# Query projections of a PEER mixer as three single-pass products of split weights and tokens

**Trace summary.** The page is one execution under the profiler, slowest core; times in us unless marked ns, Lnnn a source line. Parts: engine busy times, 40 slices in busy tenths (PEclk is TensorE's granted clock), DMA queues, the critical chain, the costliest instruction groups (busy, mean ns, idle before and its releaser), DMA issues.

```text
span 2567.7 us, 37060 instructions
## 1 busy us (share of the span) xinstructions
PE 2111.3 (82%) x13801; PEld 1536.5 (60%) x13801; DVE 1201.5 (47%) x3472; ACT 632.5 (25%) x959; POOL 939.8 (37%) x844
## 2 busy tenths in 40 slices
PE   8897899999998666666678788999999996666666
PEld 3553579999997333333346234799999983333332
DVE  2432369914333433576256942699223333333332
ACT  1421114454553000000024341144545540000000
POOL 0001006970002565666203130059720015655654
PEclk9668999999999888888786899999999998888877
DMA  5415324454446999999801141434545459999997
GB/s 214 174 54 189 132 106 142 154 166 163 165 165 218 327 340 338 347 345 342 291 14 42 51 126 33 140 107 152 165 161 166 166 184 329 341 336 347 331 336 284
DMA packets 164884, 525.36 MB, mean 205 GB/s; under 512 B 20930, under 2 KB 37090, under 8 KB 164194
## 3 DMA queue, kind: packets, MB, share of 16 engines
q0 software_dynamic: 88064, 311.21, 34.0%
q1 hardware_dynamic: 76642, 211.79, 24.2%
HBM read 520.23 MB, written 2.69 MB: 204 GB/s over the span
## 4 chain that ended last, share of the span: by engine, by line
PE 59%; DMA 17%; POOL 9%; DVE 7%; issue 5%; ACT 2%; SPq 0%; another core or an unknown queue 0%; DVEq 0%; ACTq 0%; POOLq 0%; PEldq 0%
DMA v_slot<-in_peer_v,v_rows 15%; PE bank L636 15%; PE bank L781 10%; PE bank L783 9%; PE bank L782 9%; PE bank L840 8%; POOL v_slot L586 6%; POOL u_low L575 3%; PE bank L656 1%; PE bank L1092 1%; PE bank L835 1%; DVE s_turned L1512 1%; DVE s_tmp L2067 1%; DMA region<-in_cache_a_kt 1%; PE bank L665 1%
## 5 line engine op out<-in xcount | busy, mean ns | idle before, releaser
L586 POOL DMA_INDIRECT v_slot<-in_peer_v,v_rows x576 | 543.6, 944 | 791.6 <-PE bank L783 441.1
L781 PE MATMUL bank<-h_parts,u_high 128*128 128x288 f32 x2048 | 606.7, 296 | 6.1 <-POOL u_low L575 5.5
L782 PE MATMUL bank<-h_parts,u_high 128*128 128x288 f32 x2048 | 604.4, 295 | 0.0
L783 PE MATMUL bank<-h_parts,u_low 128*128 128x288 f32 x2048 | 602.8, 294 | 0.0
L840 PE MATMUL bank<-v_slot,weight_columns 128*32 128x512 f32 x2048 | 329.5, 772 | 277.2 <-DMA v_slot<-in_peer_v,v_rows 258.7
L575 POOL TENSOR_TENSOR u_low<-u_slot,u_high 128x1024 fp32r<-128x1024 f32 x120 | 320.3, 2679 | 369.3 <-ACT u_high L1283 369.3
L781 PEld LDWEIGHTS bank<-h_parts,u_high 128*128 128x128 f32 x2048 | 384.1, 188 | 9.4 <-POOL u_low L575 8.9
L783 PEld LDWEIGHTS bank<-h_parts,u_low 128*128 128x128 f32 x2048 | 385.8, 188 | 0.0
L782 PEld LDWEIGHTS bank<-h_parts,u_high 128*128 128x128 f32 x2048 | 384.6, 188 | 0.0
L1283 ACT CAST u_high<-u_slot 128x1024 fp32r<-128x1024 f32 x256 | 268.8, 1050 | 399.9 <-PE bank L783 277.7
L840 PEld LDWEIGHTS bank<-v_slot,weight_columns 128*32 128x32 f32 x2048 | 72.7, 126 | 403.6 <-issue 339.2
(11 more groups left out here) (339 smaller groups left out, 2174.0 us busy)
## 6 DMA issues: line engine op xcount, KB each, us to landing
u_slot<-in_peer_ut SPq DMA_DIRECT2D x256, 512.0 KB, 3.3
w_q<-in_peer_w_q SPq DMA_DIRECT2D x8, 2048.0 KB, 16.0
v_slot<-in_peer_v,v_rows POOLq DMA_INDIRECT x576
region<-in_ev_w_in SPq DMA_DIRECT2D x4, 2048.0 KB, 15.7
region<-in_cache_a_kt SPq DMA_DIRECT2D x8, 960.0 KB, 12.0
region<-in_cache_a_v SPq DMA_DIRECT2D x8, 960.0 KB, 14.1
region<-in_pool_kv POOLq DMA_DIRECT2D x32, 128.0 KB, 3.0
region<-in_pool_kv SPq DMA_DIRECT2D x32, 128.0 KB, 5.4
```

The source lines that it names most:

```text
L586: pool.indirect_dma_start(out=VS[n % NVS], out_offset=None, in_=v_rows, in_offset=bass.IndirectOffsetOnAxis(ap=IDX[:, t:t + 1], axis=0)).t ...
L781: pe.matmul(bank, uh, HR[:, 0, c, :], start=(c == 0), stop=False)
L782: pe.matmul(bank, uh, HR[:, 1, c, :], start=False, stop=False)
L783: ins = pe.matmul(bank, ul, HR[:, 0, c, :], start=False, stop=(c == KC - 1))
```

**Timings so far.**

| what | value |
|---|---|
| time, median of 3 runs | 2564.57 us (2561.41 to 2569.48) |
| the profiled execution: its own time, its span | 2569.36 us, 2567.7 us |
| TensorE busy | 2111.3 us, 82% of the span |
| VectorE, ScalarE, GpSimd busy | 1201.5, 632.5, 939.8 us |
| chain that ended last: TensorE, DMA, GpSimd | 59%, 17%, 9% |
| query projection matmuls, mean of one record | 418 ns, 130.7 us in all |
| ScalarE, high part of a hidden row (128x1024) | 1050 ns, x256 |
| GpSimd, low part of a hidden row (128x1024) | 2679 ns, x120 |

**Reference program.**

```python
def peer(h, w_q, sub_k1, sub_k2, u_tab, v_tab):
    ...
        q = (xc @ w_q).reshape(P_CHUNK, P_HEADS, 2, P_DKEY // 2)
        s1 = jnp.einsum('thd,hkd->thk', q[:, :, 0], sub_k1)
        s2 = jnp.einsum('thd,hkd->thk', q[:, :, 1], sub_k2)
        v1, i1 = lax.top_k(s1, P_TOPK)
        v2, i2 = lax.top_k(s2, P_TOPK)
        ...
        eid = jnp.take_along_axis(cid, j, axis=-1)
        g = jax.nn.softmax(sc.astype(F32), axis=-1)
        act = jax.nn.gelu(jnp.einsum('td,thkd->thk', xc, u_tab[eid]).astype(F32))
        return jnp.einsum('thk,thkd->td', g * act, v_tab[eid].astype(F32)).astype(h.dtype)
```

**Patch.** The tokens are split tile by tile, each part after its turn, and the projection waits for all three. ScalarE rounds the weights of each block of 128 columns into one of four buffers `W_QHIGH`, which lie in the first buffer of the hidden rows; GpSimd subtracts them in place in the weight buffer. The projection of a block is 24 fp32r matmuls in place of 8 fp32 ones. `HTOK` moves 40 columns down so that it doesn't lie over the split tokens.

```diff
-        HTOK = r3.take(3, D)
+        HTOK = tile_at("h_tokens", [3, D], RING_0 - 40)
...
+        W_QLOW = [tile_at(f"w_q_low{n}", [KC, 512], HB[1 + n // 2] + 4096 * (n % 2), F32R) for n in range(4)]
+        W_QLOWS = (W_QLOW, W_QLOW[2:4] + W_QLOW[0:2])
+        W_QHIGH = [tile_at(f"w_q_high{n}", [KC, P], HB[0] + D * n, F32R) for n in range(4)]
...
# GpSimd, ahead of the hidden rows
+                for m in range(2 * PH):
+                    cols = slice(m % 4 * P, m % 4 * P + P)
+                    pool.wait_ge(sem("w_q_high"), 2 * PH * l + m + 1)
+                    pool.tensor_tensor(W_QLOWS[l][m // 4][:, :, cols], W_QS[l][m // 4][:, :, cols], W_QHIGH[m % 4].bitcast(F32),
+                                       ALU.subtract).then_inc(sem("w_q_low"), 1)
...
# TensorE
+                pe.wait_ge(sem("h_split"), 3 * (l + 1))
                 for m in range(2 * PH):
-                    if m % 4 == 0:
-                        pe.wait_ge(sem(f"w_q_loaded{m // 4}"), 16 * (l + 1))
+                    pe.wait_ge(sem("w_q_low"), 2 * PH * l + m + 1)
                     bank = to_act()
-                    mm(bank[:, 0:NT], [(W_QS[l][m // 4][:, c, m % 4 * P:m % 4 * P + P], HT[:, c, :]) for c in range(KC)]).then_inc(a_full, 1)
+                    pairs = []
+                    for c in range(KC):
+                        high, low = W_QHIGH[m % 4][:, c, :], W_QLOWS[l][m // 4][:, c, m % 4 * P:m % 4 * P + P]
+                        pairs += [(high, HR[:, 0, c, :]), (high, HR[:, 1, c, :]), (low, HR[:, 0, c, :])]
+                    mm(bank[:, 0:NT], pairs).then_inc(a_full, 1)
...
# ScalarE
+                def w_q_high(m):
+                    if m % 4 == 0:
+                        act.wait_ge(sem(f"w_q_loaded{m // 4}"), 16 * (l + 1))
+                    act.copy(W_QHIGH[m % 4], W_QS[l][m // 4][:, :, m % 4 * P:m % 4 * P + P]).then_inc(sem("w_q_high"), 1)
+
+                act.wait_ge(sem("x_updated"), 2 * l + 1)
+                for m in range(3):
+                    w_q_high(m)
                 for m in range(2 * PH):
+                    if m + 3 < 2 * PH:
+                        w_q_high(m + 3)
                     copy_out(QT[:, m, :], full()[:, 0:NT], "peer_q_ready")
...
# VectorE, at the end of turned(t)
+                    link(dve.tensor_copy(HR[:, 0, :, a:a + rows], HT[:, :, a:a + rows]))
+                    TT(HR[:, 1, :, a:a + rows], HT[:, :, a:a + rows], HR[:, 0, :, a:a + rows].bitcast(F32), ALU.subtract)
+                    say("h_split")
...
# VectorE, at the start of peer(l)
-                link(dve.tensor_copy(HR[:, 0], HT))
-                TT(HR[:, 1], HT, HR[:, 0].bitcast(F32), ALU.subtract)
-                say("h_split")
```

More of the change, by code:

```diff
@@ L468, in peer_loads @@
                         sp.wait_ge(sem("peer_q_ready"), 16 * (l + 1))
-                        sp.wait_ge(sem("h_split"), l + 1)
+                        sp.wait_ge(sem("h_split"), 3 * (l + 1))
                     if e >= 4:
@@ L786, in peer @@
                 pe.wait_ge(a_free, na[0])
-                pe.wait_ge(sem("h_split"), l + 1)
                 for e in range(NK):
```

**After the run.** Slower: a run takes 0.6% more time than it did.

| | before | after |
|---|---|---|
| time, median of 12 runs each | 2568.01 us (2561.41 to 2573.24) | 2583.41 us (2574.62 to 2591.13) |
| ratio to before, 95% interval | | 1.006 (1.0049 to 1.0071) |
| the profiled execution: its own time, its span | 2569.36, 2567.7 us | 2590.08, 2588.4 us |
| TensorE busy | 2111.3 us | 2100.9 us |
| GpSimd, ScalarE busy | 939.8, 632.5 us | 1021.3, 665.9 us |

The kernel became slower by 0.6%, 15 us, although TensorE has less to do. In the first layer it took 576.31 - 309.88 = 266.4 us before and 583.67 - 310.86 = 272.8 us after; in the second 266.4 and 273.7 us. So the two stages are 13.7 us longer together.

A forecast was written before the change was run, and what follows sets the result against it. TensorE was taken to bound the kernel where the change acts. The projection saves 12.5 us per layer, a later start costs 2.7: net 9.8 per layer, 19.6 in all, 2564.6 - 19.6 = 2545 us, range 2536 to 2556.

The forecast's parts named there:

- nothing gives the gain back: VectorE's search starts at the same moment as before and ends before the routes' exponentials, so the 9.8 us per layer stay.
- the token split that now stands ahead of the projection: VectorE's split of tiles 1 and 2 (about 1.9 and 0.8 us) delays the first projection matmul by 2.7 us.
- strongest way to a slower kernel: GpSimd's subtractions beside VectorE's search take 4.5 us a block and pace TensorE: 12 us lost per layer, about 2589 us; slower 0.04.
- The projection's own saving: On TensorE a block costs 3.10 us instead of 3.88, sixteen cost 49.5 instead of 62.1: 12.5 us less per layer.
- the window that gave 0.129 us a matmul: TensorE's hidden rows, 775 matmuls in 100 us, taken as the rate for the projection's 24 matmuls a block.
- the forecast's unchanged loss there: First projection blocks run at the lower clock in both kernels, five in 22.64 us where 19.4 would do; expected unchanged.
- the hidden rows pass on what comes before them: Hidden rows behind the projection keep TensorE 100% busy, so its saving moves everything behind it, through the second layer too.

**Why the prediction was wrong.**

The forecast was 19.6 us faster; the kernel became 15 us slower.

**Main cause.** The forecast said that VectorE's search for the top 16 scores starts when it did before and ends before the routes are needed, so that nothing gives the gain back. This step failed. The search doesn't have to be late at its end to hold TensorE: TensorE writes scores into four banks that the search gives back one by one, and the ninth bank of a layer, that of the 32 sample tokens, stood ahead of the first hidden row. It needs the fifth bank back. The search's start did move, to 35.3 us after the first turn of tile 1's tokens (128 tokens) from 31.3 us, but the wait comes from what follows it. Before the change TensorE reached this point 49.8 us after the search began (341.16 to 390.95 us), and the bank was back after 46.7 us (by 387.87 us). That is 3.1 us of slack. The search begins after the first five of the 16 blocks, and the forecast's own saving on the other 11 is 11 x 0.78 = 8.6 us, so its numbers held a wait of 5.5 us per layer. After the change TensorE waited 8.4 us per layer there and then ran 1.4 us slower at a lower clock. Of the 8.4 us, 4.4 come from the shorter projection (it took 7.5 us off these 11 blocks, 3.1 were slack) and 4.0 from the slower search, whose fifth bank came back after 50.7 us. With the sample tokens' scores moved behind hidden row 5 the kernel took 0.9993 of before in place of 1.006: 17 us, about half of the distance between forecast and result. The same move in the kernel before was worth nothing that shows (0.9991, interval 0.9974 to 1.0008).

**Second cause.** GpSimd slows VectorE. The forecast put the token split that now stands ahead of the projection at 2.7 us, and the start of the projection came 8.4 us later in each layer. The forecast took the split's durations from a stretch in which GpSimd did nothing, while the change starts GpSimd's subtractions in that stretch. Beside them VectorE's subtraction for tile 1 took 3.25 us in place of 1.23, the one for 32 tokens 2.44 us in place of 0.42. With GpSimd left out of the projection, ScalarE rounding the weights a second time in its place, both were at 1.23 and 0.42 us, the start was 5.0 us earlier, and the 3.4 us that were left are the price of the split itself. That kernel took 1.0011 of before, 12.6 us less than with GpSimd at work. With GpSimd at work but its first subtraction held back until the tokens were split, VectorE's was at 1.23 us too. In the search three sums took 2.62, 1.73 and 1.75 us for 0.69; these are the 4.0 us by which the bank came back later. So the two causes overlap in the wait for the bank. From the turn of tile 1's tokens to the turn of the routes, both layers together, the moved scores gave back 20.1 us, GpSimd left out 16.7 us, and both together 29.4 us, 7.4 less than the sum.

The Trainium skill, SBUF — State Buffer, section "Who interferes with whom", has the rule: "A DVE instruction with two SBUF inputs contends with a GpSimd instruction that reads SBUF", and whichever comes first holds the shared ports until it ends. The traces agree: each of the three slowed sums ended 0.54 or 0.55 us after the GpSimd subtraction that had begun before it, and all sums of the search averaged 1697 ns in the kernel after against 787 ns before, from 345 to 390 us (four of 690 ns and one of 1170 ns, beside GpSimd's subtraction for a hidden row). MATCH_REPLACE8 on scores in a bank stayed at 280 to 281 ns. The casts of the token split have one SBUF input and took longer too (0.69 to 1.14 us, 0.29 to 0.79), which is another case than that of the quoted sentence.

The forecast's strongest way to a slower kernel had the same two engines with the roles reversed: GpSimd slowed beside the search to 4.5 us a block and pacing TensorE. GpSimd took 2.48 us a block on average over all 32 and TensorE never waited for it in the projection; VectorE was the one that lost.

**What held.** The projection's own saving: 12.80 us for four blocks in place of 15.52, 3.20 us a block. That is 10.9 us per layer, not 12.5, since the window that gave 0.129 us a matmul also counted the routes' turns among its 775 instructions (30, for 745 of the hidden rows); with 0.133 us a matmul the block comes out at 3.20. In the first layer's trace it is 11.9 us, because the five blocks at the start, in part at the lower clock, took 18.29 us for 22.64, a little more than the forecast's unchanged loss there allows. That the hidden rows pass on what comes before them held as well: in the first layer the hidden rows began 7.3 us later than before (400.67 for 393.34 us) and row 56 came 7.4 us later. And with both waits away, the sample tokens' scores moved and GpSimd left out of the projection, the stretches from the turn of tile 1's tokens to the turn of the routes were 6.8 and 8.9 us shorter than before, where the forecast had 9.8 each, and the kernel was 0.48% faster than before (interval 0.26% to 0.7%), 12 us where the forecast had 19.6. No kernel tried had both waits away and the exact queries, so the best time of the full computation stays open.

**What to carry to other kernels.**

Before crediting an engine with saved time, follow it to the next thing it needs from another engine, and read the slack there: a ring of buffers that a slower engine gives back is a limit even if that engine finishes early enough in the end. Work that leaves the critical path for another engine must be costed with what will run beside it afterwards, not with what ran beside it in the trace; VectorE and GpSimd are the pair to look at first. Where the wait is for a buffer, moving its last user behind the next long stage can be worth as much as making anything faster (17 us here, for no work saved, and nothing in the kernel before, where the buffer was free in time).

**What the runs showed of the hardware.**

- VectorE beside GpSimd: a subtraction of 32 tokens by 8 chunks (128x256), 0.42 us alone, took 2.44 us; one of 128x1024, 1.23 us alone, took 3.25 us. Both are longer by 2.02 us, though one is four times the size of the other, and three sums of 128x512 in the search ended 0.54 to 0.55 us after GpSimd's instruction of 2.4 us that had begun before them. So it is a wait for that instruction to end, not a slower rate. Casts were hit too, and less: 0.69 to 1.14 us, 0.29 to 0.79 us.
- The granted clock fell in an 8.4 us wait between two busy stretches (from 1.00 at its start to 0.50 in its last 2.85 us), and the 32 by 128 score matmuls behind it took 3.82 us for 2.39. After a wait of 5.2 us, in the kernel with GpSimd left out of the projection, they took 4.05 us. So both waits cost more than their length.
- fp32 against three fp32r products for 128x128 by 128x288, at full clock: 15.52 / 32 = 0.485 us and 3 x 0.133 = 0.40 us, so the split saves 18%.
